# Router with its weights stationary in four column groups, and a placement and a weight split exchanged

**Profile.** How to read it: one execution, slowest core, us unless ns; L and a number is a source line. 1 busy time by engine, 2 the same in 40 slices (tenths; PEclk the granted TensorE clock), 3 DMA queues, 4 the chain that set the end, 5 groups by cost and what they waited for, 6 DMA issues and landing times.

```text
span 600.5 us, 7974 instructions
## 1 busy us (share of the span) xinstructions
PE 526.1 (88%) x3092; PEld 436.2 (73%) x3092; DVE 443.9 (74%) x714; ACT 269.2 (45%) x374; POOL 97.4 (16%) x124
## 2 busy tenths in 40 slices
PE   3798999999999972788999999979999999999660
PEld 0468999997899971566778888967788877787320
DVE  1246778989798211888839979676999898997895
ACT  1335121111223110886741113446888878785263
POOL 0005700003000000322000000031212231300441
PEclk9987999999999995989999999698999999999786
DMA  7987984629785221399149503558999999988578
GB/s 287 396 316 226 261 290 145 217 93 272 269 300 183 70 75 68 80 377 259 25 120 373 173 36 106 176 193 329 368 417 417 399 403 381 409 339 317 182 244 172
DMA packets 55263, 146.54 MB, mean 244 GB/s; under 512 B 7320, under 2 KB 16083, under 8 KB 49080
## 3 DMA queue, kind: packets, MB, share of 16 engines
q1 hardware_dynamic: 41800, 110.51, 51.8%
q0 software_dynamic: 10688, 33.90, 17.4%
q10 hardware_dynamic: 2736, 1.61, 0.9%
HBM read 127.60 MB, written 23.35 MB: 251 GB/s over the span
## 4 chain that ended last, share of the span: by engine, by line
PE 20%; DMA 16%; DVE 15%; ACT 5%; issue 4%; SPq 2%; POOL 1%; DVEq 0%; POOLq 0%; ACTq 0%
DMA uni<-in_w_expert_out 10%; PE PS L1664 4%; PE PS L1665 4%; PE PS L1666 4%; DVE act_lo L1417 3%; DMA raw<-v_scratch 2%; PE PS L1947 2%; DVE w_lo L1349 2%; ACT act_hi L913 2%; SPq L463 2%; DVE w_lo L1092 1%; DMA uni<-bias_windows 1%; PE PS L1934 1%; PE PS L1833 1%; PE PS L1850 1%
## 5 line engine op out<-in xcount | busy, mean ns | idle before, releaser
L1664 PE MATMUL PS<-w_hi,act_hi 128*128 128x512 f32 x252 | 101.6, 403 | 1.8 <-DVE act_lo L1438 0.9
L1738 PE MATMUL PS<-act_hi,w_hi 128*128 128x320 f32 x320 | 99.0, 317 | 0.0
L1666 PE MATMUL PS<-w_hi,act_lo 128*128 128x512 f32 x252 | 98.5, 391 | 0.0
L1665 PE MATMUL PS<-w_lo,act_hi 128*128 128x512 f32 x252 | 98.2, 390 | 0.0
L1739 PE MATMUL PS<-act_lo,w_hi 128*128 128x320 f32 x320 | 97.7, 313 | 0.0
L1349 DVE TENSOR_TENSOR w_lo<-raw,w_hi 128x2048 fp32r<-128x2048 f32 x32 | 73.1, 2286 | 3.7 <-POOL small L637 2.1
L1126 DVE SCALAR_TENSOR_TENSOR uni<-raw,uni 128x512 f32<-128x512 f32 x112 | 75.2, 746 | 0.0
L1743 PE MATMUL PS<-act_hi,w_lo 128*128 128x320 f32 x320 | 73.7, 312 | 0.0
L904 ACT ACTIVATE w_hi<-raw 128x2048 fp32r<-128x2048 f32 x32 | 61.3, 1916 | 16.0 <-DMA raw<-in_w_expert_in 12.3
L1738 PEld LDWEIGHTS PS<-act_hi,w_hi 128*128 128x128 f32 x320 | 61.3, 192 | 3.4 <-issue 3.3
L1739 PEld LDWEIGHTS PS<-act_lo,w_hi 128*128 128x128 f32 x320 | 61.2, 191 | 0.0
(11 more groups left out here) (253 smaller groups left out, 870.2 us busy)
## 6 DMA issues: line engine op xcount, KB each, us to landing
raw<-in_w_expert_in SPq DMA_DIRECT2D x32, 1024.0 KB, 13.5
raw<-in_w_ada SPq DMA_DIRECT2D x24, 1024.0 KB, 7.6
uni<-in_w_expert_out SPq DMA_DIRECT2D x16, 1024.0 KB, 13.5
raw<-in_w_in SPq DMA_DIRECT2D x12, 1024.0 KB, 8.0
expert_rows<-uni POOLq DMA_DIRECT2D x15, 512.0 KB, 8.2
expert_rows<-g POOLq DMA_DIRECT2D x2, 2560.0 KB, 11.9
g<-in_x_sample SPq DMA_DIRECT2D x2, 2048.0 KB, 14.0
raw<-in_w_out SPq DMA_DIRECT2D x4, 1024.0 KB, 6.4
```

Of the source, the lines that this page charges most:

```text
L1664: T.matmul(out, lh, rh, start=first, stop=False)
L1665: T.matmul(out, lh, rl, start=False, stop=False)
L1666: return T.matmul(out, ll, rh, start=False, stop=last)
L1738: T.matmul(out, a, h_hi[:, k, sl], start=f, stop=False)
```

**Old kernel.**

- median of 3 runs: 599.97 us (598.57 to 600.89)
- the profiled execution, its span: 602.16 us, 600.5 us
- TensorE busy, mean granted clock: 526.1 us (88%), 0.943
- VectorE busy: 443.9 us (74%)
- ScalarE busy: 269.2 us (45%)
- HBM read and written over the span: 251 GB/s
- chain that ended last: PE 20%, DMA 16%, DVE 15%, ACT 5%

**Reference program.**

```python
xs = _layer_norm(ALPHA * xs + ga * mix, ln1_g[l], ln1_b[l])
t = (xs * (1 + cf) + sf).reshape(-1, D)                     # input of the router and of the experts
g_prob = softmax(t @ wg + bg);  g_p, g_idx = top_k(g_prob, 1)        # wg: 1024 x 4
e_logits = (t @ we + be).reshape(-1, N_GROUPS, EXPERTS_PER_GROUP)    # we: 1024 x 16
e_prob = softmax(take_along_axis(e_logits, g_idx, axis=1)[:, 0])
e_p, e_idx = top_k(e_prob, TOP_K)
hid = jnp.einsum("nd,edf->nef", t, w_exp_in);  a, up = jnp.split(hid, 2, axis=-1)
act = silu(a) * up * gate[:, :, None]
out = jnp.einsum("nef,efd->nd", act, w_exp_out)
```

**Patch.**

- `router(n)` makes the weights, padded to 32 columns, stationary and moves the transposed tokens. Block k goes to column group k % 4, so partitions 32g to 32g+31 of bank 4 hold the sum of two blocks, transposed. ScalarE copies this (`logits_copy`), and `router_fold` multiplies the copy with a constant 128x24 matrix that adds the four groups and turns them back.
- ScalarE makes that copy ahead of `root`, the square root of the next tile's variance.
- `put(NT - 3)` moves between the two halves of the last tile, where `expert_wlo(0, 0, 0)` was; that split moves behind the gate differences, and `expert_wlo(0, 0, 1)` behind the counts. `rank` of the last `mix_out` comes two steps earlier and `fill(NT - 3)` ahead of the last router.
- Two semaphores are merged into a third.

```diff
-        wr = sb("wr", [P, KD, NR])
+        wr = sb("wr", [P, KD, 32])
+        group_fold = const[:, C_FOLD:C_FOLD + NR]
+        group_logits = uni[:, 7760:7760 + P]
...
-            nc.gpsimd.memset(wr[:, :, NG:E_AT], 0.0).then_inc(s_rpz, 1)
+            nc.gpsimd.memset(wr[:, :, :], 0.0).then_inc(s_rpz, 1)
...
+            def logits_copy(n):
+                act.wait_ge(s_lp, n + 1)
+                nc.scalar.activation(group_logits, PS[:, 4, 0:P], ACT.Copy).then_inc(s_lcp, 1)
...
             root(0)
-            for n in range(1, NT):
-                if n < NT - 1:
-                    normed(n - 1)
-                    h2_copy(n - 1)
-                    root(n)
+            for n in range(1, NT - 1):
+                normed(n - 1)
+                h2_copy(n - 1)
+                logits_copy(n - 1)
+                root(n)
...
             h2_copy(NT - 2)
+            logits_copy(NT - 2)
             root(NT - 1)
             expert_whi(0, 1)
             h2_copy(NT - 1)
+            logits_copy(NT - 1)
...
                     if last and h == 1:
-                        expert_wlo(0, 0, 0)
+                        put(NT - 3)
...
-                if last:
-                    put(NT - 3)
                 inverse(n)
...
             V.tensor_tensor(d12, e_top[:, :, 1], e_top[:, :, 0], ALU.subtract).then_inc(s_d12, 1)
-            expert_wlo(0, 0, 1)
+            expert_wlo(0, 0, 0)
             for h in range(2):
                 ks = slice(4 * h, 4 * h + 4)
                 dve.wait_ge(s_g0h, h + 1)
...
             V.tensor_copy(cnt, PS[:, 6, 64:64 + NE])
+            expert_wlo(0, 0, 1)
             dve.wait_ge(s_gi, 1)
...
-                        if n >= 2 and (c, k) == (0, 4):
+                        if n >= 2 and (c, k) == (0, 3):
                             router(n - 2)
+                        if n >= 2 and (c, k) == (0, 5):
+                            router_fold(n - 2)
                         if n >= 3 and (c, k) == (1, 0):
                             fill(n - 3)
-                        if n >= 2 and (c, k) == (1, 4):
+                        if n >= 2 and (c, k) == (1, 2 if n == NT - 1 else 4):
                             rank(n - 2)
...
                 for k in range(KD):
-                    if k % 4 == 0:
-                        pe.wait_ge(s_h2c, 2 * n + 1 + k // 4)
-                    mm = T.matmul(PS[:, 2 if n == NT - 1 else 6, 0:NR], h2_T[:, k, :], wr[:, k, :], start=(k == 0), stop=(k == KD - 1))
-                mm.then_inc(s_lg, 1)
+                    if k == 0:
+                        pe.wait_ge(s_h2c, 2 * n + 2)
+                    g = k % 4
+                    mm = T.matmul(PS[32 * g:32 * g + 32, 4, 0:P], wr[:, k, :], h2_T[:, k, :], start=(k < 4), stop=(k >= 4))
+                mm.then_inc(s_lp, 1)
+
+            def router_fold(n):
+                pe.wait_ge(s_lcp, n + 1)
+                T.matmul(PS[:, 2 if n == NT - 1 else 6, 0:NR], group_logits, group_fold, start=True, stop=True).then_inc(s_lg, 1)
...
             gather_first(0)
             router(NT - 2)
             gather_first(1)
+            router_fold(NT - 2)
             turn_h2(NT - 1)
+            fill(NT - 3)
             router(NT - 1)
+            router_fold(NT - 1)
             rank(NT - 2)
-            fill(NT - 3)
             gather_first(2)
...
+                           np.eye(P, dtype=np.float32).reshape(P, 4, 32)[:, :, 0:24].sum(1)], axis=1).astype(np.float32)
```

More of the change, by code:

```diff
@@ L68, in build @@
     C_SEL = C_COL + P
-    C_END = C_SEL + 2
+    C_FOLD = C_SEL + 2
+    C_END = C_FOLD + NR
     ctx = ExitStack()
@@ L239, in build @@
         s_small = sem("small_rows_loaded")
-        s_silu = sem("silu_steps")
+        s_silu = sem("silu_and_condition_steps")
         s_rows = sem("rows_transposed")
-        s_cols = sem("cols_ready")
         s_raw = [[sem(f"raw_{b}_half_{h}_loaded") for h in range(2)] for b in range(2)]
         s_ada = sem("ada_half_chunks_multiplied")
-        s_cond = sem("condition_ready")
         s_ar = sem("mod_sums_copied")
@@ L315, in build @@
         s_lg = sem("logits_sum_ready")
+        s_lp = sem("logits_by_group_ready")
+        s_lcp = sem("logits_by_group_copied")
         s_one = sem("choices_of_tile_ready")
@@ L1080, in _ @@
             dve.wait_ge(s_rows, 1)
-            V.tensor_copy(cols[:, :], PS[:, 0, 0:P]).then_inc(s_cols, 1)
-            dve.wait_ge(s_cols, 1)
-            V.tensor_copy(cond[:, :, 0:2], cols[:, 96:96 + 2 * KD].rearrange("p (j k) -> p k j", j=2)).then_inc(s_cond, 1)
+            V.tensor_copy(cols[:, :], PS[:, 0, 0:P]).then_inc(s_silu, 1)
+            dve.wait_ge(s_silu, 3)
+            V.tensor_copy(cond[:, :, 0:2], cols[:, 96:96 + 2 * KD].rearrange("p (j k) -> p k j", j=2)).then_inc(s_silu, 1)
             link(V.tensor_scalar(cols[:, 8:16], cols[:, 8:16], 1.0, None, ALU.add))
@@ L1141, in _ @@
                 link(V.memset(conv_y[:, :, at:at + 1], 0.0))
-            dve.wait_ge(s_cond, 1)
+            dve.wait_ge(s_silu, 4)
             for h in range(2):
@@ L1745, in project @@
                     mm.then_inc(s_acc, 1)
-            pe.wait_ge(s_cond, 1)
+            pe.wait_ge(s_silu, 4)
             ada(0)
@@ L2128, in constants @@
                            np.tile(chunks, (P, 1)).astype(np.float32),
-                           np.eye(P, dtype=np.float32).reshape(P, 4, 32)[:, :, 0:2].sum(1)], axis=1).astype(np.float32)
+                           np.eye(P, dtype=np.float32).reshape(P, 4, 32)[:, :, 0:2].sum(1),
+                           np.eye(P, dtype=np.float32).reshape(P, 4, 32)[:, :, 0:24].sum(1)], axis=1).astype(np.float32)
 _INS = ["x_prompt", "x_sample", "cache_k", "cache_v", "c", "c_ctx", "w_ada", "b_ada", "w_in", "conv_w", "rpb", "w_out",
```

**Effect.** New time over old: 1.0147, so slower.

The changed kernel takes 607.43 us (605.56 to 610.93, 4 runs) against 599.27 us for the kernel before in the same comparison: the ratio is 1.0147, 95% interval 1.0112 to 1.0183, so 8.2 us slower. The profiled execution of the changed kernel took 607.6 us with a span of 605.9 us; the profiled execution of the kernel before took 602.16 us with a span of 600.5 us, which is 2.9 us above its median. So of the 8.2 us between the medians the two traces show 5.4, and where that execution of the kernel before lost its 2.9 us is not known.

The account below looks back on a forecast made before the run. Bounds: TensorE up to 369 us, later the experts' waits for transfers, with SyncE's queue held by the moved split. Sum: +9 us for the late copy, less 1 us for overlap, +8 us: 608.0 us, range 603 to 612 us.

Parts of the forecast that it names:

- the strongest way to a faster kernel: Expert loads: they land far sooner on an otherwise idle queue, the 3 to 4 us gained reach the experts, 596.5 us; faster 0.10.
- The router: Router matmuls on TensorE in the loop: half of 1.70 us goes, about 0.8 us for each of three routers.
- The choices sooner: Last tile: choices and placements done some 3 to 4 us sooner, gate differences at about 386 instead of 389.43 us.
- The copy of the gathered rows 9 us later: ScalarE, first expert: the copy waits behind that of the late output weights, ending at 401.4 us; before at 392.51 us.
- The overlap I took off, 1 us: In the sum: 1 us less for overlap that may have been missed, from +9 us to +8 us.
- Nothing wins the start back: Experts after the start: they wait for transfers, 15.04 us in one piece, so the late start stays to the end.

Follow-up runs that it names:

- exchange alone: The kernel before with only the moves of put(NT - 3) and the split expert_wlo(0, 0, 0), router as before: 609.52 us, ratio 1.019.

**Why the prediction was right.**

**The main cause, shown.** The kernel became 8.2 us slower (599.27 to 607.43 us) because the moved weight split released a load late, and two loads that had nothing to do with the split stood behind it in SyncE's program order. The third expert's first half has to wait for the low part of the first expert's first half. In the kernel before that split ended at 370.24 us, in the changed one at 385.86 us. The second expert's second half waits last for the last tile's input, which VectorE had finished at 374.6 us in the changed kernel; it was issued at 386.7 us, and the output weights behind it at 387.2, where the kernel before issued them at about 377.2 and 379.3. Nor did they land sooner on the otherwise idle queue, which I had named as the strongest way to a faster kernel: the output weights took 9.2 us where I had read 8.1. In ScalarE's program the split of those weights comes first and the copy of the first expert's gathered rows behind it, so ScalarE stood idle 15.25 us, although TensorE had gathered the rows by 386.1 us, and began that copy at 398.26 instead of 392.51 us. Two runs show it from both sides. The changed kernel with the two loads issued ahead of the blocked one took 597.79 us, level with the kernel before (ratio 0.9998, 0.9972 to 1.0023). The kernel before with only the blocked load held until the gate differences took 607.96 us (ratio 1.0138, 1.0092 to 1.0184).

**The router.** I said that column groups would halve its 1.70 us. They took two thirds off: 0.57 us in the chain. The Trainium skill has this move in "TensorEngine Tiling (Array Packing)", When to Use Tiling, as swapping the stationary and the streaming operand and adding four times column tiling where the streaming operand has 32 columns. This trace shows a factor of 3.0, without the fold and the copy behind it. TensorE also runs the fold, and its first matmul behind the new router stood 0.43 us in the chain instead of 0.32. Between two fixed points of a tile, the transposes and the first matmuls that fill the token lists, the kernel before (the first two lines) took 8.12 us and the changed one 7.39 us with as many matmuls of the projection between them:

```profile
355.05 0.87 PE PS L1923 x8
...
363.17 0.35 PE PS L1963 x4
```

```profile
353.39 0.87 PE PS L1934 x8
...
360.78 0.35 PE PS L1980 x4
```

So the saving on TensorE is 0.73 us a router, close to the 0.8 us that I had put into the sum. With the new router alone the kernel took 599.17 us (ratio 0.999, 0.9954 to 1.0025), so this saving does not reach the end in a size that the runs can tell from zero. In its profiled execution the last gathers on TensorE, at the lower clock in part, stood in front of the first expert, whose gathered rows were copied from 389.79 us instead of 392.51. The span of that execution was 5.0 us shorter (595.5 instead of 600.5 us), but both are single executions, and the medians do not confirm it.

**The choices sooner.** I said 3 to 4 us; the gate differences came 5.9 us sooner, and 0.9 us of that the changed kernel was already ahead before its first router, when it issued the second expert's first half at 325.05 instead of 325.97 us. The sign was right and the size too small. None of it shows in the time, since the blocked loads ended last.

**The copy of the gathered rows 9 us later.** This term was too large: it was 5.75 us. The split ended 2.4 us sooner than the 388.3 us that I took, and the issues followed one another in 0.85 and 0.5 us where I had allowed about 2 and 1.5; the transfer's 9.2 us instead of 8.1 took some of that back.

**The overlap I took off, 1 us.** This step was a guess, and right behind the wait the traces go the other way: I left TensorE's clock out. TensorE had been busy at full clock (granted 1.00) up to 386 us and then stood idle from 386.7 to 399.62 us; the granted clock fell to 0.50, that is 1.2 GHz, and the first expert's matmuls followed each other at 0.43 us until 405.1 us. In the kernel before they followed at 0.23 us, at 2.4 GHz. The first expert's up projection took 8.4 us instead of 5.8 up to ScalarE's reading of its result. The Trainium skill, "TensorE: Matmul & The Clock Gate", What's actually happening, names the same two levels; the rows agree with both.

These 2.6 us do not reach the end in full. Behind the up projection the kernel before waited for VectorE's splits, 4.9 us up to the down projection, while the changed kernel waited 3.9 us; and behind that wait eleven matmuls of the kernel before took 0.42 us or more each in its chain, at the lower clock, against eight of the changed one. The first matmul of the down projection and the turn of the third expert's rows, in the chain of the kernel before and then of the changed kernel:

```profile
404.51 0.79 PE PS L1664
...
412.56 0.90 PE PS L2004 x8
```

```profile
411.91 0.65 PE PS L1673
...
419.26 0.90 PE PS L2023 x8
```

So the lag was 5.75 us at the copy, 8.4 at the end of the up projection, 7.4 at the down projection, 6.7 at the turn behind it, and 5.4 at the end of the span. At that turn the lag is only about 1 us more than at the copy, and that much at most is left of the low clock. The rest of the 8.2 us between the medians these two traces cannot give, since the one before lies 2.9 us above its median. So the direction, the path and the waits of the forecast were right, but that 608.0 came within 0.6 us of 607.43 is partly luck: the late copy had been put 3 us too high, and what fills the gap is only in part accounted for.

**Nothing wins the start back.** That held in the main: from 430 to 520 us the DMA share is 0.99 or more in both kernels, and the output weights that were issued at 451.78 us in the kernel before were issued at 458.50 in the changed one, still 6.7 us later. In the six profiled executions the time from the start of the copy of the gathered rows to the end of the span was 208.0 us (kernel before), 207.6 (changed), 209.5 (the two loads ahead of the blocked one), 205.7 (new router alone), 208.3 (exchange alone) and 207.4 (only the load held). The start itself lies between 388.87 and 400.31 us. So the end follows this copy, to within about 4 us, whether it comes early or late. With the exchange alone it began at 399.94 us and the kernel took 609.52 us (ratio 1.019). Whether a copy earlier than in the kernel before is a gain is not shown: the 2.7 us (new router alone) and 3.6 us (two loads ahead) are read against an execution 2.9 us above its median, and the medians are level.

**What to carry to other kernels.**

Before an instruction is moved, list who waits for its semaphore, and then what stands behind each waiter in its own program order: here the price was paid by two loads that did not depend on the moved split at all. Where a queue's next issue may be blocked, put the issues that are free, and needed sooner, ahead of it; that alone was worth 9.6 us between the changed kernel (607.43 us, ratio 1.0147 to the kernel before) and the reordered one (597.79 us, ratio 0.9998). A long wait also has to be priced with the clock behind it: after 13 us of idle TensorE the next stage took 2.6 us longer. But such a term is carried to the end only as far as the kernel before does not wait there for something else; here at most about 1 us of it was left after the next stages. And a forecast that hits the median has to be checked term by term: a profiled execution can itself lie 3 us off its median, as the one of the kernel before does.

**What the runs showed of the hardware.**

Sixteen passes of the router took 1.70 us with 128 stationary columns and 24 moving ones, and 0.57 us with 32 stationary columns, 128 moving ones and four column groups in turn. In the first form the 24 columns did not set the time: sixteen passes of the gathers with 128 stationary and 128 moving columns took 1.78 us (at 370.83 us in the chain of the kernel before), hardly more. Whether the narrower weights or the four column groups gave the saving was not tried apart. The recorded weight loads agree, with a median of 192 ns for 128 columns (the first line) and 110 ns for 32 (the second):

```profile
L1934 PEld LDWEIGHTS PS<-wr,uni x80: 186/192/192, 329.4 to 381.7; 128*128 128x128 f32 x80
```

```profile
L1946 PEld LDWEIGHTS PS<-uni,wr x80: 106/110/111, 328.1 to 376.3; 128*32 128x32 f32 x80
```

The Trainium skill, "TensorE: Matmul & The Clock Gate", LDWEIGHTS, says that a weight load's time goes by its columns; the direction agrees here, while these recorded durations fall by a factor of 1.7 where the columns fall by 4.
